# Eleven cache copies of a decoder step, moved from between the page loads to one place behind the last page step

## The chip, the cores and the metric

The kernel runs on all 8 cores of one Trainium2 chip. Each core computes its own share (128 of 1024 prompt tokens and one of eight sample sequences); the cores exchange nothing. The metric is the device time in microseconds of the slowest core. Before the change the median of three runs is 592.16 us (591.2 to 593.58).

## The reference, cut to what matters

One layer of a hybrid decoder: RMSNorm, one input projection for two attention branches, their merge, an output projection, then a SwiGLU FFN. Branch A is a differential attention; for a sample sequence it runs over 4096 past tokens kept in pages of 128. Branch B is a dilated window attention in three groups, whose state is the last 128, 512 or 2048 rows of keys and values. The part that the change touches is the new state of branch B for the sample sequence: the old rows, moved on by the eight new tokens.

```
def dilated_attn_sample(q, k, v, buf, dil):
    t = q.shape[1]                                   # 8 new tokens
    kc = jnp.concatenate([buf[:, :, 0], k], axis=1)
    vc = jnp.concatenate([buf[:, :, 1], v], axis=1)
    ...
    new_buf = jnp.stack([kc[:, t:], vc[:, t:]], axis=2)   # old rows 8.. and the new ones
    return o, lse, new_buf
```

Per core the old rows that stay are 120, 504 and 2040 rows of 512 floats. They are copied from DRAM to DRAM, and nothing in the kernel reads the copies. The new rows are stored apart.

## The kernel before

Each engine runs its own list of instructions, and semaphores tie them together. TensorE's order is one list of steps made by `prompt_schedule()`: products of the projection in sections (`k`, `v`, `q`; lines 968, 978, 998), attention of the prompt (`score` L1023, `turn_a` L1051, `values` L1060), and between them the steps of the sample sequence over its pages.

**The page loop.** The 32 pages go in 16 duos. Each duo has a `d_score` step (keys, TensorE line 1077) and a `d_values` step (values, line 1096); the 32 such steps in TensorE's order are the list `duos`. POOL (GpSimd) loads the pages: for step number l it waits until step l - 2 is done, since there are two page buffers, and issues two indirect DMAs of 512 KB (line 880). After steps 10 to 20 POOL also issues one copy of old state rows each (line 887), eleven in all, at most 256 rows per copy. A copy is cut in 16 equal contiguous pieces. All of POOL's DMAs are in one queue, q0 in the profile. Each copy adds 16 to the semaphore `s_shift`, for which SP waits at the very end of the kernel (line 136).

**SP's queue.** All other loads are issued by SP, in q1, in the order of its program: the weights of the projection sections (line 729) into buffers as they come free. Once the last section's last product is done (a wait on TensorE) SP issues the gate phase's loads: ring units 4 to 7 (line 810), the window keys `b_kT` (line 814, 1664 KB), ring units 8 to 11; then, when four gates are done, the window values (line 820, 1664 KB) and the core's own x (lines 821 and 822, 544 KB, the second with rows of 32 bytes); then ring units 12 and on, each when the gate eight before it is done. The ring has eight slots of 512 KB; units 0 to 3 have been loaded ahead into other buffers.

**The gate phase.** TensorE's steps of `finish()` are in a fixed order: the 16 gates (line 1109, one unit each), the last attention units, the window scores that read `b_kT` (line 1130), the window values (line 1155). A gate waits for its unit's semaphore. Then come the merge and the FFN in `merge_and_ffn`: up, out (L1885), gate/up (L1905) and down (L1921) products, whose weights come through the same ring (issued in line 1844).

Of the kernel before, what the change touches and what calls it, by code (L numbers as in the profile page):

```python
# [28 lines left out]
DEC_B, DEC_T = 8, 8  # L29
# [368 lines left out]

SHIFT_ROWS = 256
SHIFTS = [(g, at, min(SHIFT_ROWS, w - DEC_T - at)) for g, w in enumerate(WIN) for at in range(0, w - DEC_T, SHIFT_ROWS)]  # L400
SHIFT_AFTER = 10
OPENING = 16


# [9 lines left out]
def prompt(nc, d, sb, ps, sem, keep, s_shift, s_out, block):  # L414
# [7 lines left out]
    with ctx:  # L422
# [8 lines left out]
        with ExitStack() as early:  # L431
# [3 lines left out]
                ("b_peak", 8))  # L435
        b_pT, b_sc, b_o, b_same, b_best, b_peak = (sb(ctx, name, [P, w])[:, :] for name, w in late)
        sb(ctx, "b_rest", [P, 2 * KT * CW - sum(w for _, w in late)])
        LAST_SEEN = DB_SEEN - 3 * 512
        SLICES = 4
# [108 lines left out]
        s_z = sem("p_product")  # L548
# [54 lines left out]
        def split_of(kind, section):  # L603
            return SPLIT_ORDER.index((kind, section))
# [11 lines left out]
        def product(*step):  # L616

            return products.index(step) + 1
# [99 lines left out]
        duos = [s for s in products if s[0] in ("d_score", "d_values") and s[1] < D_STEPS]  # L718
# [113 lines left out]
        @block.gpsimd  # L832
        def _(pool):
            nc.gpsimd.memset(keep["eps"][:, :], EPS).then_inc(s_set, 1)
            nc.gpsimd.memset(keep["ones"][:, :], 1.0).then_inc(s_set, 1)
            nc.gpsimd.memset(xg[:, :, OWN:OWN_PAD], 0.0).then_inc(s_set, 1)
            nc.gpsimd.memset(total_dec[:, :], 0.0).then_inc(s_set, 1)
            nc.gpsimd.memset(angles[:, :, 0:E], 1.0).then_inc(s_spread, 1)
            nc.gpsimd.memset(angles[:, :, E:2 * E], 0.0).then_inc(s_spread, 1)
            nc.gpsimd.memset(keep["qsA"][:, :, :], 0.0).then_inc(s_set, 1)  # L840
            nc.gpsimd.memset(keep["qsB"][:, :, :, :], 0.0).then_inc(s_set, 1)
            nc.gpsimd.memset(keep["kTnB"][:, :, :, :], 0.0).then_inc(s_set, 1)
            nc.gpsimd.memset(keep["vnA"][:, :], 0.0).then_inc(s_set, 1)
            nc.gpsimd.memset(keep["vnB"][:, :], 0.0).then_inc(s_set, 1)

            pool.wait_ge(s_gain, 16)
            for k in range(KT):
                pool.wait_ge(s_x[k], 16)
                nc.gpsimd.tensor_scalar(xg[:, k, P:OWN], x_in[k][:, SEQ:TOK], gain[:, k:k + 1], None, ALU.mult)
                nc.gpsimd.tensor_scalar(xg[:, k, 0:P], x_in[k][:, 0:P], gain[:, k:k + 1], None, ALU.mult).then_inc(s_xg, 1)  # L850
            pool.wait_ge(s_rt, 32)
            pool.wait_ge(s_spread, 2)
            for c, src in enumerate(rope):
                nc.gpsimd.tensor_copy(angles[:, :, c * E:c * E + ROT], src).then_inc(s_spread, 1)
            pool.wait_ge(s_rstd, 1)
            pool.dma_start(rstd_near[0:P // 4, :], rstd[3 * P // 4:P, 1:5]).then_inc(s_near, 16)
            pool.dma_start(rstd_near[P // 4:P, :], rstd[0:3 * P // 4, 2:6]).then_inc(s_near, 16)
            pool.wait_ge(s_z, product("v", 0, 2))
            pool.dma_start(table[:, :], d["page_table"].to_broadcast([P, PAGES])).then_inc(s_lam_in, 16)
            pool.dma_start(part[:, :], d["c_part"]).then_inc(s_lam_in, 16)  # L860
            for j in range(2):
                pool.dma_start(lq[:, j, :], d[f"lambda_q{j + 1}"].to_broadcast([P, E])).then_inc(s_lam_in, 16)
                pool.dma_start(lk[:, j, :], d[f"lambda_k{j + 1}"].to_broadcast([P, E])).then_inc(s_lam_in, 16)

            pool.wait_ge(s_idx, 3)
            pool.wait_ge(s_lo, KT)
            pool.wait_ge(s_xg, KT)
            pool.wait_ge(s_sq, KT)
            for l, step in enumerate(duos):
                if l == 0:  # L870
                    pool.wait_ge(s_z, product("q", 3, 1))
                elif l == 1:
                    pool.wait_ge(s_wlo, SLICES * (split_of(VALUE, 1) + 1))
                    pool.wait_ge(s_z, product("v", 1, 0))
                else:
                    pool.wait_ge(s_z, product(*duos[l - RING_A]))
                src = d["cache_k"] if step[0] == "d_score" else d["cache_v"]
                for j in range(DUO):
                    g = step[1] * DUO + j
                    pool.indirect_dma_start(pages[l % RING_A][:, j, :], None, src[:, :],  # L880
                                            bass.IndirectOffsetOnAxis(rows[:, g:g + 1], 0)).then_inc(s_page[l % RING_A], 16)
                if SHIFT_AFTER <= l < SHIFT_AFTER + len(SHIFTS):

                    g, first, rows_moved = SHIFTS[l - SHIFT_AFTER]
                    src = d[f"state_win{g}"][DEC_T + first:DEC_T + first + rows_moved, :]
                    dst = d[f"old_win{g}_sample"][first:first + rows_moved, :]
                    pool.dma_start(dst.rearrange("w n -> (w n)").rearrange("(a m) -> a m", a=16),
                                   src.rearrange("w n -> (w n)").rearrange("(a m) -> a m", a=16)).then_inc(s_shift, 16)

        FIRST = len(pieces_of(0))  # L890

# [295 lines left out]
        def _(act):  # L1187
# [36 lines left out]
            for step in order:  # L1224
# [10 lines left out]
                elif kind == "first_out":  # L1235
                    act.wait_ge(s_first, 1)
                    act.wait_ge(s_wlo, 2 * SLICES)
                    for p in range(2 * FIRST):
                        _, cols, dst = key_piece(0, p)
                        nc.scalar.activation(dst, banks[:, p * 512:p * 512 + cols.stop - cols.start],  # L1240
                                             ACT.Copy).then_inc(s_firste, 1)
# [13 lines left out]
                elif kind == "k":  # L1255
                    act.wait_ge(s_z, j + 1)
                    free = last_unit_before(n)
                    if i == 0 and free is not None:
                        before = sections_before(n)
                        act.wait_ge(s_s, free + 1)  # L1260
                        act.wait_ge(s_turn, max(turn("turn_k", s, 0) for s in before))
                        act.wait_ge(s_new, max(copy_of("new_k", s, 0) for s in before))
                    _, cols, dst = key_piece(n, i)
                    nc.scalar.activation(dst, z[:, 0:cols.stop - cols.start], ACT.Copy).then_inc(s_evac, 1)  # L1264
                elif kind == "v":
# [954 lines left out]
```

## Time and profile before

| | us |
|---|---|
| median of 3 runs | 592.16 |
| the profiled execution, its own time | 593.7 |
| its span on core 0, the slowest | 591.9 |
| spans of the 8 cores | 586.3 to 591.9 |
| TensorE (PE) matmul busy | 569.9 (96%) |
| PE weight load busy | 517.9 (87%) |
| VectorE, ScalarE, POOL busy | 272.9, 198.5, 92.0 |
| SP's DMA queue q1 | 83.30 MB, 42.6% of 16 engines |
| POOL's DMA queue q0 | 39.17 MB, 21.5% |

All times are us from the start of the span. PE is TensorE, PEld its weight loads, SPq the issuing part of SP; a line such as L880 is a line of the kernel. A window's row holds its start and end, its length, the busy us and (x) instructions of PE, PEld, DVE, ACT and POOL, the granted share of the TensorE clock, the mean busy share of the 16 DMA engines, and the GB/s that they moved. Timelines and chains give start and duration, the line, the operation with output <- input, and in brackets the idle time before it and what ended it. Busy time of an engine does not say what it costs; what matters is where TensorE has to wait.

### The profile page before, as it was taken

To read this page: it belongs to the slowest core of one execution; us is meant where nothing else is said; L and a number is where in the kernel's file an instruction comes from. 1 tells how busy PE (TensorE), PEld (TensorE's weight loads), DVE (VectorE), ACT (ScalarE), POOL (GpSimd) and SP (SyncE) were. 2 spreads that over 40 slices of the span, in tenths; PEclk is the share of its full clock that TensorE was granted. 3 is DMA by queue.
4 is the path that set the end of the run, shared out by engine and by line. 5 is a ranking of instruction groups with operands and counts; after the bars stand their busy time and mean duration, and the time that the engine had idled before them with its cause. 6 is when DMAs were issued, how large, how long until landed. Compare 5 with 4: busy or idle time off the path is not lost.

```text
span 591.9 us, 11717 instructions; the slowest of 8 cores (586.3 to 591.9 us)
## 1 busy us (share of the span) xinstructions
PE 569.9 (96%) x4761; PEld 517.9 (87%) x4761; DVE 272.9 (46%) x700; ACT 198.5 (34%) x454; POOL 92.0 (16%) x116
## 2 busy tenths in 40 slices
PE   6899999899999999999999999999999999999994
PEld 6899989788897978888888888888889999999994
DVE  2686996514554246542574344654562722221002
ACT  3884434423422334342343333334344210001110
POOL 3700220121222233232122221000000000000000
PEclk9999999999999999999999999999999999999998
DMA  8998526642637767685555534069967688888970
GB/s 217 297 320 288 155 69 183 215 143 72 231 100 242 227 196 211 216 239 157 209 157 170 192 123 162 21 188 341 303 203 262 202 281 281 289 279 280 310 254 38
DMA packets 35221, 123.21 MB, mean 208 GB/s; under 512 B 6000, under 2 KB 10000, under 8 KB 32176
## 3 DMA queue, kind: packets, MB, share of 16 engines
q1 hardware_dynamic: 25344, 83.30, 42.6%
q0 software_dynamic: 9824, 39.17, 21.5%
q8 instruction: 38, 0.62, 0.4%
q14 instruction: 15, 0.12, 0.1%
HBM read 119.94 MB, written 7.96 MB: 216 GB/s over the span
## 4 chain that ended last, share of the span: by engine, by line
PE 85%; DVE 5%; DMA 4%; ACT 3%; issue 2%; SPq 1%; DVEq 0%; ACTq 0%
PE p_z L998 18%; PE p_z L978 16%; PE m_b L1905 13%; PE m_b L1921 7%; PE p_z L1109 5%; PE p_t L1060 4%; DMA p_kT<-w_sections 4%; PE p_z L968 4%; PE p_scores L1023 3%; PE m_b L1885 2%; PE p_z L1077 2%; PE p_z L1096 2%; PE p_t L1051 1%; PE p_z L992 1%; PE p_scores L1041 1%
## 5 line engine op out<-in xcount | busy, mean ns | idle before, releaser
L998 PE MATMUL p_z<-p_whi,h_hi 128*128 128x256 f32 x328 | 95.6, 292 | 0.6 <-ACT p_val L1285 0.5
L998 PE MATMUL p_z<-p_wlo,h_hi 128*128 128x256 f32 x328 | 92.0, 280 | 0.0
L998 PE MATMUL p_z<-p_whi,h_lo 128*128 128x256 f32 x328 | 91.9, 280 | 0.0
L1905 PE MATMUL m_b<-m_h,ring 128*128 128x136 f32 x672 | 78.2, 279 | 0.0
L1905 PEld LDWEIGHTS m_b<-m_h,ring 128*128 128x128 f32 x672 | 78.0, 190 | 0.0
L978 PE MATMUL p_z<-h_hi,p_whi 128*128 128x344 f32 (+1 forms) x224 | 73.0, 326 | 0.0
L978 PE MATMUL p_z<-h_hi,p_wlo 128*128 128x344 f32 (+1 forms) x224 | 70.4, 314 | 0.0
L978 PE MATMUL p_z<-h_lo,p_whi 128*128 128x344 f32 (+1 forms) x224 | 70.4, 314 | 0.0
L998 PEld LDWEIGHTS p_z<-p_whi,h_hi 128*128 128x128 f32 x328 | 61.8, 188 | 8.7 <-ACT p_val L1285 5.0
L998 PEld LDWEIGHTS p_z<-p_wlo,h_hi 128*128 128x128 f32 x328 | 61.8, 188 | 0.0
L998 PEld LDWEIGHTS p_z<-p_whi,h_lo 128*128 128x128 f32 x328 | 61.8, 188 | 0.0
L880 POOL DMA_INDIRECT p_pages<-cache_k,p_rows x32 | 31.3, 979 | 147.0 <-PE p_z L1077 129.1
L978 PEld LDWEIGHTS p_z<-h_hi,p_whi 128*128 128x128 f32 x224 | 42.2, 188 | 5.6 <-issue 4.1
L880 POOL DMA_INDIRECT p_pages<-cache_v,p_rows x32 | 31.9, 996 | 80.0 <-PE p_z L1096 42.1
L978 PEld LDWEIGHTS p_z<-h_hi,p_wlo 128*128 128x128 f32 x224 | 42.2, 189 | 0.0
L978 PEld LDWEIGHTS p_z<-h_lo,p_whi 128*128 128x128 f32 x224 | 42.2, 188 | 0.0
L1921 PE MATMUL m_b<-m_hid,ring 128*128 128x136 f32 x352 | 40.9, 279 | 0.0
L1921 PEld LDWEIGHTS m_b<-m_hid,ring 128*128 128x128 f32 x352 | 40.8, 190 | 0.0
L1285 ACT ACTIVATE p_val<-p_z,p_rstd 128x256 f32<-128x256 f32 x37 | 17.4, 471 | 46.3 <-PE p_z L998 46.2
L1392 DVE TENSOR_TENSOR p_wlo<-p_raw,p_whi 128x512 fp32r<-128x512 f32 x36 | 24.3, 690 | 15.7 <-ACT p_whi L1201 15.1
L1264 ACT ACTIVATE p_kT<-p_z 128x344 f32<-128x344 f32 (+1 forms) x28 | 12.4, 444 | 54.2 <-PE p_z L978 54.2
L1961 ACT ACTIVATE m_silu<-m_gate 128x136 f32<-128x136 f32 x22 | 7.0, 316 | 64.3 <-DVE m_gate L2049 64.2
(313 smaller groups left out, 912.3 us busy)
## 6 DMA issues: line engine op xcount, KB each, us to landing
ring<-w_own SPq DMA_DIRECT2D x90, 512.0 KB, 5.1
p_raw<-w_sections SPq DMA_DIRECT2D x13, 1024.0 KB
old_win_sample<-state_win POOLq DMA_DIRECT2D x8, 512.0 KB
p_kT<-w_sections SPq DMA_DIRECT2D x3, 1024.0 KB, 11.0
p_pages<-xT SPq DMA_DIRECT2D x4, 516.0 KB, 16.0
p_prob<-w_sections SPq DMA_DIRECT2D x2, 1024.0 KB, 7.6
p_pages<-w_sections SPq DMA_DIRECT2D x2, 1024.0 KB, 9.0
p_raw<-w_own SPq DMA_DIRECT2D x4, 512.0 KB, 5.3
```

The lines of the kernel that those rows point to most:

```text
L880: pool.indirect_dma_start(pages[l % RING_A][:, j, :], None, src[:, :], bass.IndirectOffsetOnAxis(rows[:, g:g + 1], 0)).then_inc(s_page[l % ...
L968: mm = nc.tensor.matmul(z[:, 0:OWN], raw(l)[:, k, i * P:(i + 1) * P], xg[:, k, 0:OWN], start=(k == 0), stop=(k == KT - 1))
L978: mm = nc.tensor.matmul(z[:, 0:cols.stop - cols.start], a[:, k, half * P:(half + 1) * P], b[:, k, cols], start=(k == 0 and part_ == 0), st ...
L998: mm = nc.tensor.matmul(z[:, 0:CW], a[:, k, tok], b[:, k, :], start=(k == 0 and part_ == 0), stop=(k == KT - 1 and part_ == 2))
L1023: mm = nc.tensor.matmul(scores[:, c, b * P:(b + 4) * P], qT[half, h, 0:P], key_tiles(NG + h // 2, h % 2, half, b, 4), start=True, stop=True)
L1060: mm = nc.tensor.matmul(t[:, 0, :], aT[:, b, :], val[buf][:, at, half * P:(half + 1) * P], start=(b == 0), stop=(b == blocks_of(n) - 1))
L1109: mm = nc.tensor.matmul(z[:, 0:OWN], w[:, k * P:(k + 1) * P], h_own[:, k, 0:OWN], start=(k == 0), stop=(k == KT - 1))
L1264: nc.scalar.activation(dst, z[:, 0:cols.stop - cols.start], ACT.Copy).then_inc(s_evac, 1)
L1285: nc.scalar.activation(val[buf][:, at, :], z[:, 0:CW], ACT.Copy, scale=rstd_of(tiles_of(n)[i])).then_inc(s_evac, 1)
L1392: nc.vector.tensor_tensor(w_lo[:, ks, :], raw(l)[:, ks, :], w_hi[:, ks, :].bitcast(F32), ALU.subtract).then_inc(s_wlo, 1)
L1905: mm = nc.tensor.matmul(out, w[:, k * P:(k + 1) * P], h2[:, k, :], start=(k == 0), stop=(k == KT - 1))
L1921: mm = nc.tensor.matmul(out, w[:, k * P:(k + 1) * P], hid[:, f, :], start=(f == 0), stop=(f == FB - 1))
```

## The change

The constant `SHIFT_AFTER` goes, and so does the branch in POOL's page loop. Behind the loop POOL waits for the product of the last step of `duos` (`d_values` of duo 15) and then issues the same eleven copies one after the other, on the same queue and with the same pieces.

```
-SHIFT_AFTER = 10
 ...
             for l, step in enumerate(duos):
                 ...
-                if SHIFT_AFTER <= l < SHIFT_AFTER + len(SHIFTS):
-
-                    g, first, rows_moved = SHIFTS[l - SHIFT_AFTER]
-                    src = d[f"state_win{g}"][DEC_T + first:DEC_T + first + rows_moved, :]
-                    dst = d[f"old_win{g}_sample"][first:first + rows_moved, :]
-                    pool.dma_start(dst.rearrange("w n -> (w n)").rearrange("(a m) -> a m", a=16),
-                                   src.rearrange("w n -> (w n)").rearrange("(a m) -> a m", a=16)).then_inc(s_shift, 16)
+            pool.wait_ge(s_z, product(*duos[-1]))
+            for g, first, rows_moved in SHIFTS:
+                src = d[f"state_win{g}"][DEC_T + first:DEC_T + first + rows_moved, :]
+                dst = d[f"old_win{g}_sample"][first:first + rows_moved, :]
+                pool.dma_start(dst.rearrange("w n -> (w n)").rearrange("(a m) -> a m", a=16),
+                               src.rearrange("w n -> (w n)").rearrange("(a m) -> a m", a=16)).then_inc(s_shift, 16)
```

## Rows read from the trace of the kernel before

**Rows 1.** Windows of core 0: page loop, gate phase, FFN.
```profile
180.00:275.00 95.00, 93.82 (x755) 81.36 (x754) 42.06 (x102) 32.80 (x73) 27.48 (x33) 1.00 0.74 227
275.00:370.00 95.00, 93.97 (x795) 79.43 (x795) 45.92 (x115) 33.59 (x77) 22.00 (x22) 1.00 0.49 159
390.00:391.00 1.00, 1.00 (x10) 0.16 (x8) 1.00 (x6) 0.00 (x0) 0.00 (x0) 1.00 0.35 37
393.00:407.00 14.00, 14.00 (x114) 12.60 (x114) 5.54 (x14) 5.34 (x12) 0.00 (x0) 1.00 1.00 316
419.00:427.00 8.00, 8.00 (x80) 6.73 (x78) 4.39 (x9) 2.97 (x7) 0.00 (x0) 1.00 1.02 379
500.00:580.00 80.00, 80.00 (x693) 80.00 (x692) 12.61 (x42) 9.12 (x28) 0.00 (x0) 1.00 0.81 272
```

**Rows 2.** The copies by their tile: ns min/median/max, first and last start us.
```profile
L887 POOL DMA_DIRECT2D old_win_sample<-state_win x11: 552/555/566, 181.5 to 267.3; - x11
```

**Rows 3.** Timeline of POOL: start, duration, a page load, and its wait before.
```profile
210.25 0.97 POOL L880 DMA_INDIRECT p_pages<-cache_k,p_rows  x1 [10.84 <-PE p_z L1077]
```

**Rows 4.** DMA issues of the whole trace: the copies, their number and size.
```profile
old_win_sample<-state_win POOLq DMA_DIRECT2D x8, 512.0 KB
...
old_win_sample<-state_win POOLq DMA_DIRECT2D x2, 496.0 KB
...
old_win_sample<-state_win POOLq DMA_DIRECT2D x1, 240.0 KB
```

**Rows 5.** Timeline of TensorE: last value duo, first use of b_kT, ring unit 12.
```profile
384.48 1.07 PE L1096 MATMUL p_z<-p_pages,p_dkeep 128*32 128x256 f32 x16
...
409.27 1.06 PE L1130 MATMUL p_z<-b_kT,qsB 128*32 128x512 f32 x10
...
427.38 2.10 PE L1109 MATMUL p_z<-xg,ring 128*128 128x136 f32 x16
```

**Rows 6.** Timeline of SP's queue in the gate phase: start and time to issue.
```profile
391.37 0.45 SPq L814 DMA_DIRECT2D b_kT<-win_kT  x1
...
400.63 11.10 SPq L822 DMA_DIRECT2D x_own<-xT  x1
411.77 3.37 SPq L810 DMA_DIRECT2D ring<-w_own  x1
```

**Rows 7.** DMA issues at 391.4 and 411.7 us; last column us to landing.
```profile
b_kT<-win_kT SPq DMA_DIRECT2D x1, 1664.0 KB, 12.9
...
ring<-w_own SPq DMA_DIRECT2D x1, 512.0 KB, 7.7
```

**Rows 8.** Chain of waits, 180 to 350 us: the same score step in three sections.
```profile
188.44 1.92 PE p_scores L1023 x8
...
256.84 1.92 PE p_scores L1023 x8
...
324.92 1.92 PE p_scores L1023 x8
```

**Rows 9.** Windows of core 0 behind a page issue.
```profile
210.25:212.75 2.50, 2.50 (x24) 0.80 (x20) 1.34 (x4) 0.75 (x3) 2.19 (x3) 1.00 0.00 0
212.75:214.00 1.25, 1.25 (x12) 1.22 (x9) 1.25 (x3) 0.39 (x1) 0.45 (x2) 1.00 0.83 206
```

**Rows 10.** The window 262 to 270 us of every core: first and last of eight.
```profile
262.00:270.00 8.00, 8.00 (x62) 7.19 (x62) 2.29 (x6) 4.20 (x11) 3.31 (x5) 1.00 1.00 247
...
262.00:270.00 8.00, 8.00 (x56) 7.96 (x55) 2.34 (x5) 1.83 (x4) 1.55 (x3) 1.00 1.11 284
```

**Rows 11.** SP's issue at 254.5 us; DMA queues from 255.5 to 258.5: packets, MB, share.
```profile
254.52 0.35 SPq L729 DMA_DIRECT2D p_raw<-w_sections  x1
...
q0 software_dynamic: 199, 1.10, 119.8%
```

**Rows 12.** TensorE's timeline and core 0's window around its wait ahead of 117.46 us.
```profile
117.46 1.01 PE L1051 MATMUL p_t<-ident,p_prob 128*128 128x128 f32 x4 [1.87 <-DVE p_st L1580]
...
116.00:120.00 4.00, 2.54 (x20) 1.23 (x20) 0.49 (x3) 3.26 (x10) 0.00 (x0) 0.70 0.00 1
```

## Prediction

> **What bounds the kernel now.** I read the windows by stretch first [rows 1]. In both 95 us stretches of the page loop TensorE is busy 93.82 and 93.97 us, and from 500 us on it is busy 80.00 of 80.00. TensorE sets the time; nothing else is ever waited for long. The same rows show where the DMA engines stand. In the page stretch with the copies they are busy 74% and move 227 GB/s, in the next one, without them, 49% and 159 GB/s. In the slice 390 to 391 their share is 0.35, so the gate phase's loads begin to flow at about 390.5, and then the engines are full: 316 GB/s at a share of 1.00 from 393 to 407, 379 at 1.02 from 419 to 427. In the FFN they still move 272 GB/s at 0.81. So the kernel has a quiet place for copies, where they now stand, and a crowded one, the head of the gate phase. I then looked at who asks for data in the crowded place, when it lands and when TensorE uses it [rows 5 to 7], because the change puts 5.5 MB there.
>
> **What the change does, and what it costs.** Eleven POOL instructions of 0.55 to 0.57 us each, the first at 181.5 and the last at 267.3 us [rows 2], go out of the page loop and come back behind a wait for the product of the last value duo. They are 8 x 512 + 2 x 496 + 240 KB = 5328 KB = 5.46 MB, read from and written to DRAM [rows 4].
>
> *The page loop, what is removed.* On POOL the copies cost 11 x 0.56 = 6.2 us, all beside TensorE: POOL is idle most of the loop (27.48 busy us of 95, [rows 1]). What could be won is TensorE's wait for pages or weights that came late behind a copy. The same score step recurs at 188.44, 256.84 and 324.92 us [rows 8]: the period with nearly all the copies is 68.40 us, the next, with one or none, 68.08. That is 0.32 us, and I take a gain of 0.3. The two ends: nothing, and 1.2 us, since TensorE idles only 95 - 93.82 = 1.18 us in the whole stretch.
>
> *The new wait.* TensorE runs the last value duo at 384.48 for 1.07 us [rows 5], so POOL goes on at about 385.6. Its last page load must have landed for that product, and behind the wait POOL's list holds only the copies: the wait itself delays nobody. The kernel's end waits for the copies too, but 5.46 MB started at 386 are over long before 590 us even at a tenth of what the engines move.
>
> *The copies in their new place.* POOL issues one per 0.56 us, from 385.6 to 391.7. A POOL issue reaches the DMA engines some 2.5 us later: behind the page load issued at 210.25 [rows 3] the engines move nothing until 212.75 and are then at 0.83 [rows 9]. Copies are POOL issues too, so the first moves at about 388.1 to 388.3. SP issues four ring units ahead of the window keys b_kT at 391.37, then four more, the window values and own x [rows 6]; SP's first data flows at 390.5 [rows 1]. The head start of the copies is 2.2 us.
>
> How fast do they go? No row shows copies alone for long. The nearest is 262 to 270 us, with two copies among page loads, where all cores are at the engines' limit: 247 GB/s on core 0, 284 on core 7, a mean of 267 over the eight [rows 10]. I take 267. The ends are 379, the best rate of plain loads [rows 1], and 158, half of 316, if each copied byte costs a read and a write of the memory that the ring loads share.
>
> Who goes first? At 254.52 SP issued a weight load, and from 255.5 to 258.5 the engines moved 1.10 MB in 199 packets, all of POOL's queue and none of SP's [rows 11]. The SP load waited until the pages and the copy issued before it were through. So I take service in order of arrival, by whole transfers, not a fair mix of small packets.
>
> Sum: 5.46 MB less 2.2 us x 267 = 0.59 leaves 4.87 MB, or 18.2 us, put in front of loads that already fill the engines. Against it stands what each load has in hand [rows 5 to 7]:
> - b_kT lands at 391.37 + 12.9 = 404.3 and is used at 409.27: 5.0 in hand. SP's data flows about 1 to 2 us behind its issue, so the copies that arrive before b_kT are those issued up to 389.7: eight, 3.90 MB; less 0.59, at 267, that is 12.4 us. Late by 7.4.
> - Unit 12 is issued at 411.77, because the load of own x before it, whose rows are tiny, holds SP for 11.10 us; it lands 7.7 later at 419.5 and is used at 427.38: 7.9 in hand. All eleven copies are before it, 18.2 us. Late by 10.3.
> The units and the window values between these two have as much in hand or more, with eight to eleven copies before them.
>
> These are one lateness, not two: once TensorE has lost 7.4 us at b_kT, unit 12 adds only 2.9. The path loses 10.3 us. What is late next: nothing much, since TensorE eats 272 GB/s at its full pace (the FFN's rate) and the engines give 316 to 379 [rows 1]: the ring fills again.
>
> *The clock.* A stall of 7 us is long enough to lose TensorE's full clock: a wait of 1.87 us ahead of 117.46 is followed by a granted clock of 0.70 over 116 to 120 [rows 12], that is, 2.4 of 4 us at the lower level of 1.2 GHz, half speed, at least 1.2 us of work lost. Here the slow stretch would follow the stall at b_kT, and most of it hides in the lateness of unit 12. I take 0 and keep 1.2 for the range.
>
> Total: -0.3 + 10.3 = +10.0 us. The profiled execution is 591.9 us of span and 1.8 around it, 593.7, 1.5 above the median shown, 592.16; made against its own time the sum gives 603.7, against the median 602.2. **I predict 602 us.** With the rate at 379: 5.46 / 0.379 = 14.4, less 2.2 and 7.9, is 4.3, so 596.2. With 158: the head start is 0.35 MB, 5.11 / 0.158 = 32.3, less 7.9, is 24.4, with the clock's 1.2 and the gain of 0.3 that makes 617.5.
>
> **The rivals.**
> *Nothing is late (not slower).* The SP queue keeps its rate and the copies take what is left. For that SP's loads must land by their uses: up to b_kT 4 x 0.524 + 1.704 = 3.80 MB in the 18.8 us from 390.5 to 409.27, 203 GB/s; up to unit 12 nine units, b_kT, 1.70 of window values and 0.56 of own x, 8.7 MB in 36.9 us, 235 GB/s. It decides at three quarters of the 316. Above that the copies trickle at 80 GB/s until past 455 us, beside a ring with up to eight units in hand, and TensorE never stops: 592.2 - 0.3 = 591.9, and with the whole 1.2 us of gain 591.0. For it: each of the 16 pieces of a copy is one long transfer, and an engine may give SP's queue many turns against one of those. Against it: [rows 11], and the engines have no quarter to spare before 427 us [rows 1].
>
> *Memory counts twice.* Each copied byte is a read and a write, and all eight cores reach this place within a few us of each other, while in the page loop the copies are small and apart. The price is the 158 GB/s case, 617.5 us. Against it: with two copies of 0.5 MB among the pages the eight cores still move 267 GB/s on average, far above 158 [rows 10]. For it: the ring loads are held at 316 with every engine busy, so something behind the engines already limits them.
> The Trainium skill (HBM Reference, Specifications (TRN2)) gives about 358 GB/s of memory per core when both cores of a pair stream. By that rule a copy moves at 179 GB/s and takes 30.5 us; less 2.2 and 7.9 it would be late by 20.4 and the kernel at some 612. The trace neither confirms nor excludes it: 316 and 379 lie on both sides of 358, and no row has long copies on all cores.
>
> *Partly late.* The copies slip in with a share well under half, or go at the 379 rate: 593.5 to 597 us.
>
> **How the numbers follow.** The case forecast, copies served by arrival at 220 to 379 GB/s, 597 to 608 us: 0.58. Memory twice, 608 and more: 0.16. Partly late: 0.09. Nothing late: 0.17. What this kernel's measurement can tell from no change is 0.5%, 3 us, so the bounds are 589.2 and 595.1. Faster needs more than the whole idle time of the page stretch: 0.04. Same: 0.13 of the case in which nothing is late and 0.05 of the partly late, 0.18. Slower: 0.78. The range leaves out a tenth at either end: 593 to 614.
>
> **What would show it.** In the profile after: eleven POOL issues in a row from about 385.6 and none in 181 to 268; the DMA share near 1 from 388 to about 440; b_kT landing at 412 or later, and TensorE waiting on a DMA at b_kT's products (L1130) or at a ring unit (L1109), 8 to 12 us in sum, where it now never waits for one; a granted clock under 1 behind that wait; the score period of 68.40 down to 68.1. The FFN's products should take what they took. I am wrong if SP's loads land as before beside the copies (then the service order is the failed step), or if b_kT is late by 15 us or more (then the rate is), or if TensorE stalls again in the FFN, for which I take nothing.

## The result, and the profile after

| | before | after |
|---|---|---|
| median, us | 592.16 | 618.86 (5 runs: four of 617.41 to 621.49, one of 642.16) |
| ratio, without the run of 642.16 | | 1.046, 95% interval 1.043 to 1.049 |
| span of the slowest core | 591.9 | 616.3 |
| TensorE busy | 569.9 (96%) | 576.1 (93%) |

The kernel is 4.6% slower, 27 us. The forecast was 602 with a range to 614. Executions like that of 642.16, in which some cores had a lower clock than the others, are left out of every time and ratio that follows.

The page of after, TensorE, its clock, the DMA engines in 40 slices of 15.4 us, and its matmuls:
```profile
PE 576.1 (93%) x4761; PEld 523.9 (85%) x4761; DVE 273.1 (44%) x700; ACT 199.0 (32%) x454; POOL 90.4 (15%) x116
...
PE   7999999999999999999999999635999999999995
...
PEclk8999999999999999999999999959899999999998
DMA  8999446524647344625464442989997688888980
...
L1903 PE MATMUL m_b<-m_h,ring 128*128 128x136 f32 x672 | 78.2, 279 | 0.0
...
L1107 PE MATMUL p_z<-xg,ring 128*128 128x136 f32 x192 | 27.4, 304 | 16.8 <-DMA ring<-w_own 16.7
```
The gates' products have 16.8 us of idle time before them, and a mean of 304 ns where the FFN's like products take 279. The damage is in three slices, from 385 to 431 us: a 6, a 3 and a 5 where the kernel before has nines, and the clock's digit falls to 5 in the second of them.

The waits of TensorE from 375 us on (us in total, times, longest):
```profile
PE p_z L1107 <- DMA ring<-w_own: 16.7, 2, 15.7
PE p_z L1128 <- DMA b_kT<-win_kT: 5.6, 1, 5.6
```
In the kernel before TensorE waits for no DMA from 375 us on. Its timeline there has two lines that are needed beside those of [rows 5], the first gate on ring unit 4 and a later gate, and SP issues ring units 4 to 7 so:
```profile
398.84 2.02 PE L1109 MATMUL p_z<-xg,ring 128*128 128x136 f32 x16
...
413.94 2.02 PE L1109 MATMUL p_z<-xg,ring 128*128 128x136 f32 x16
```
```profile
388.61 2.72 SPq L810 DMA_DIRECT2D ring<-w_own  x4
```
The timelines after, TensorE and then POOL and SP (start, duration, in brackets the idle time before):
```profile
380.20 1.07 PE L1094 MATMUL p_z<-p_pages,p_dkeep 128*32 128x256 f32 x16
...
387.05 7.68 PE L1107 MATMUL p_z<-xg,p_raw 128*128 128x136 f32 x64
...
410.45 3.97 PE L1107 MATMUL p_z<-xg,ring 128*128 128x136 f32 x16 [15.72 <-DMA ring<-w_own]
421.04 3.94 PE L1107 MATMUL p_z<-xg,ring 128*128 128x136 f32 x32 [1.02 <-DMA ring<-w_own]
430.61 1.93 PE L1128 MATMUL p_z<-b_kT,qsB 128*32 128x512 f32 x10 [5.62 <-DMA b_kT<-win_kT]
438.16 2.02 PE L1107 MATMUL p_z<-xg,ring 128*128 128x136 f32 x16
```
```profile
381.60 5.39 POOL L885 DMA_DIRECT2D old_win_sample<-state_win  x11 [19.24 <-PE p_z L1094]
...
384.33 3.84 SPq L809 DMA_DIRECT2D ring<-w_own  x4
388.21 0.88 SPq L813 DMA_DIRECT2D b_kT<-win_kT  x1
```
From the last page product to the end of core 0 it was 591.9 - 384.48 = 207.4 us [rows 5]; now it is 616.3 - 380.2 = 236.1, 28.7 more. (The product itself came 4.3 us sooner than in the profile before. On the other seven cores before it came at 378.91 to 381.59, so this is core 0 of that one execution, and no gain.) The waits are 22.3 of the 28.7. The other 6.2 is TensorE's busy time, 576.1 against 569.9: the first ring gate takes 3.97 us for 16 products, which at the full clock take 2.02 (438.16). 22.3 + 6.2 = 28.5.

Which of the two waits sets the end? The chain that ended last, followed back, does not pass through the first one. It has a single DMA between SP's issue and the window scores:
```profile
388.21 42.26 DMA b_kT<-win_kT
```
On cores 1, 3, 5 and 7 it is the same, with 42.0 to 42.6 us. In the kernel before, this load landed after 12.9 us [rows 7]. From the last page product to the use of b_kT it was 409.27 - 384.48 = 24.8 us, and is now 430.61 - 380.20 = 50.4: 25.6 more. From there to the later gate it was 413.94 - 409.27 = 4.7, and is now 438.16 - 430.61 = 7.6: 2.9 more, at the lower clock. That is the 28.5 once more, by the path: had unit 4 come in time, TensorE would only have waited longer for b_kT.

Windows of core 0 after (columns as in [rows 1]):
```profile
180.00:275.00 95.00, 94.15 (x758) 80.70 (x758) 42.17 (x103) 32.40 (x73) 19.85 (x21) 1.00 0.49 161
...
394.00:408.00 14.00, 0.73 (x7) 0.52 (x5) 1.34 (x2) 0.29 (x1) 0.00 (x0) 0.68 0.96 188
408.00:418.00 10.00, 7.55 (x33) 6.02 (x33) 0.00 (x0) 1.48 (x3) 0.00 (x0) 0.60 0.96 188
420.00:436.00 16.00, 9.36 (x69) 7.32 (x69) 2.96 (x10) 3.88 (x8) 0.00 (x0) 0.80 1.00 313
...
400.00:416.00 16.00, 5.55 (x24) 5.30 (x24) 0.00 (x0) 0.88 (x2) 0.00 (x0) 0.50 0.86 165
431.00:436.00 5.00, 5.00 (x36) 3.16 (x29) 0.40 (x3) 0.94 (x2) 0.00 (x0) 0.50 1.01 319
```
From 394 to 418 us the engines are as busy as ever (0.96) and move 188 GB/s; once the copies are through they move 313. The page stretch is quiet now, 161 instead of 227 GB/s, and wins 94.15 - 93.82 = 0.33 us. The clock is at its lower level, 0.50, in two stretches, the one within and behind the first wait, the other behind the last. Who has the engines, by queue (packets, MB, share of 16 engines), 394 to 408, then 408 to 418:
```profile
q0 software_dynamic: 128, 2.10, 77.6%
q1 hardware_dynamic: 128, 0.52, 18.1%
...
q0 software_dynamic: 96, 1.56, 78.6%
q1 hardware_dynamic: 96, 0.33, 17.2%
```
Here is most of the case in four rows. The copies (q0) go at 2.10 / 14 = 150 GB/s, and SP's loads (q1), which TensorE waits for, at 37. The packets of the two queues are equal in number, 128 and 128, 96 and 96; their bytes are as four to one. (Four to one and not eight, as 32 KB against 4 would be: from 394 to 408 us 64 packets are under 512 bytes, and 2.10 MB are 64 pieces of 32 KB, so half of q0's packets are small ones.) Before 394 it was different. For 386 to 393 us this is all:
```profile
q0 software_dynamic: 64, 1.03, 87.3%
```
SP had issued unit 4 at 384.33, and nothing of it moved for almost 10 us; in the kernel before its first data came 1.9 us behind the issue (388.61, 390.5). No run here settles why.

### The profile page after: what moved, and what is told of

Same layout as the page of the kernel before. It is cut to its first block, busy times and chain, and to the rows that moved or that the text cites. A ratio compares the mean times of both kernels' runs of the same rounds, so it can differ in the third digit from the quotient of the medians.

```text
span 616.3 us, 11717 instructions; the slowest of 8 cores (613.1 to 616.3 us)
## 1 busy us (share of the span) xinstructions
PE 576.1 (93%) x4761; PEld 523.9 (85%) x4761; DVE 273.1 (44%) x700; ACT 199.0 (32%) x454; POOL 90.4 (15%) x116
## 4 chain that ended last, share of the span: by engine, by line
PE 77%; DMA 10%; DVE 5%; ACT 3%; issue 2%; SPq 2%; DVEq 0%; ACTq 0%
PE p_z L996 17%; PE p_z L976 15%; PE m_b L1903 13%; DMA b_kT<-win_kT 7%; PE m_b L1919 7%; DMA p_kT<-w_sections 4%; PE p_t L1058 3%; PE p_z L966 3%; PE p_z L1107 3%; PE m_b L1883 2%; PE p_z L1094 2%; PE p_z L1075 2%; PE p_scores L1021 2%; PE p_t L1049 1%; PE p_z L990 1%
## 5 line engine op out<-in xcount | busy, mean ns | idle before, releaser
L1903 PE MATMUL m_b<-m_h,ring 128*128 128x136 f32 x672 | 78.2, 279 | 0.0
L1107 PE MATMUL p_z<-xg,ring 128*128 128x136 f32 x192 | 27.4, 304 | 16.8 <-DMA ring<-w_own 16.7
L1107 PEld LDWEIGHTS p_z<-xg,ring 128*128 128x128 f32 x192 | 25.8, 210 | 19.2 <-issue 19.1
L1563 DVE CUSTOM_DVE_ANT_0 p_prob<-p_scores,p_mask 128x1024 f32<-128x1024 f32 x16 | 19.0, 1222 | 30.5 <-PE p_scores L1021 30.5
```

Source lines behind the costliest of these rows:

```text
L1107: mm = nc.tensor.matmul(z[:, 0:OWN], w[:, k * P:(k + 1) * P], h_own[:, k, 0:OWN], start=(k == 0), stop=(k == KT - 1))
L1563: nc.vector.tensor_tensor_reduce(prob[:, cols], banks[:, cols], mask[:, 0:w], 1.0, NEG, ALU.add, ALU.max, s[:, MAX + c:MAX + c + 1]).then_ ...
L1903: mm = nc.tensor.matmul(out, w[:, k * P:(k + 1) * P], h2[:, k, :], start=(k == 0), stop=(k == KT - 1))
```

## The experiments

The theory after the result, in two parts: *memory*, a copied byte is a read and a write, and 335 to 345 GB/s of both together (2 x 150 + 37; 2 x 156 + 33) is what a core gets while all run; *turns*, once both queues flow, the engines serve them in turn, and a queue of big pieces gets most of the bytes. The rivals: it is the crowded place alone; it is the engines' rate for DRAM to DRAM; it is the removal from the page loop.

**Nothing copied.** Lines 881 to 886 of after and the final wait for them are left out, so the old rows are not written.

> Leaves out all eleven copies and the end's wait for them, so the old rows are not written. It prices the copies in both places. Theory M (behind the page steps the copies move at about 160 GB/s and hold back SP's loads; in the page loop they are beside TensorE's work): about 591.6 us, 0.3 to 0.8 below before, and 27 below after. Rival P (the page loop itself paid for the copies and the move hid a gain): 588 or less.

Measured 591.2 us, ratio 0.999 (0.9975 to 1.0002). In the page loop the copies cost some 0.7 us, 1.5 at most, and the interval holds nothing too. No place for them could have won more, and the kernel before cannot be beaten measurably by moving them.

**Issued behind the last page load, without the wait.**
```
-            pool.wait_ge(s_z, product(*duos[-1]))
```


> The changed kernel without the wait for the last value duo: the eleven copies are issued right behind the last page load, some 18 us earlier, into a stretch in which the DMA engines move 90 GB/s. Theory M (34 us of copying, whatever lies in it delays SP's loads): the copies end about 18 us sooner, at about 400 instead of 418, and the loss of 26.7 falls by about as much, to 6 to 10 us: 598 to 602. Rival Q (the queue of POOL is served first however long it is, and any backlog at 385 costs the whole stall): above 608.

Measured 602.0, 603.2 and 606.7, ratio 1.019 (1.015 to 1.022). That is just above the 598 to 602 of theory M, and far from rival Q's 608 and more. Core 2 (599.4), the window from 368 to 384 us, and the queues from 386 to 398:
```profile
368.00:384.00 16.00, 15.68 (x153) 14.50 (x151) 8.43 (x27) 5.00 (x18) 0.00 (x0) 1.00 0.98 164
```
```profile
q0 software_dynamic: 109, 1.80, 86.6%
q1 hardware_dynamic: 108, 0.09, 2.2%
```
All copies were issued by 367.3, so for 16 us they had the engines to themselves, and went at 164 GB/s with the engines 98% busy. 20 us of head start, and the loss falls from 27 to 11. TensorE waits 9.9 us at the first ring gate and not at b_kT. Where q1 moves small rows its packets again match q0's, 108 to 109, and it gets 5% of the bytes. On core 3 they don't in the same window, 356 of q1 to 89 of q0, by 4 to 1; it is not settled why.

**Pieces of 4 KB.** The copy's 16 pieces are written as 60, 124 or 128 pieces of 4 KB in the instruction.

> The changed kernel with each copy cut in pieces of 4 KB instead of 16 pieces of up to 32 KB; same bytes, same place. Theory T (an engine takes turns between the queues and a turn is a piece, so a 32 KB piece of a copy stands against 4 KB or two of the ring): SP's loads now get half to two thirds, ring unit 4 lands 10 us or more sooner than after, copies last 50 us or more, and the loss falls to 15 to 20 us, 607 to 612, since the memory's work is the same. Rival F (the queues are served in order of arrival): unit 4 lands as late as after, 617 to 620.

Measured 619.9 and 620.6, waits of 18.1 and 5.0 us. The DMA rows tell why this decides nothing: over 394 to 408 us q0 again has 2.13 MB in 131 packets, 16 KB on average with the small ones counted, four times the 4 KB asked for. The pieces are contiguous, and were moved in the old sizes. It was to test the turns and did not.

**Copies of 64 rows**, each piece 8 KB. They are 42, not the 43 of the expectation.
```
-SHIFT_ROWS = 256
+SHIFT_ROWS = 64
```


> The changed kernel with 43 copies of at most 64 rows (128 KB) instead of eleven of 256 rows; same bytes, same place. Theory T2 (the engines take turns between the queues by whole transfers, a copy's share of 32 KB per engine against 8 KB of the ring): the ring gets about half the bytes beside them, unit 4 lands 10 us or more sooner, and the whole is 3 to 8 us faster than after, 611 to 616. Rival S (the share is fixed by something else, such as one queue's depth in the memory): ring loads at 20% beside the copies as in after, first ring product at about 410, 617 to 620.

One run: 617.5. The queues on core 1 from 398 to 418 us, SP's issue of the tiny rows, and TensorE's waits:
```profile
q1 hardware_dynamic: 440, 2.79, 54.6%
q0 software_dynamic: 437, 1.79, 39.0%
```
```profile
397.25 42.31 SPq L821 DMA_DIRECT2D x_own<-xT  x1
```
```profile
PE p_z L1128 <- DMA b_kT<-win_kT: 10.2, 1, 10.2
PE p_z L1107 <- DMA ring<-w_own: 7.1, 4, 2.5
PE p_z L1153 <- DMA p_raw<-win_v: 2.7, 1, 2.7
```
Packets are equal once more, 440 and 437, and now q1 has the larger share of bytes (a part of its packets is also larger than 4 KB here). The turn is one of packets, and their size decides who gets the engines. It does not hold in every window: from 386 to 393 us q1 has 242 packets and q0 126, two to one. The Trainium skill (DMA: Bandwidth & Descriptors, Queues, rings and completion order) says that an engine goes round its queues and takes a whole packet, typically 9 to 17 descriptors, before it switches. The going round agrees. The size does not: nine or more of the ring's 4 KB pieces for each 32 KB piece of a copy would have given q1 half of the engines in the kernel after, and it had 17 to 18%. The first ring gate comes 15 us sooner, at 395, and b_kT's use comes at 416.0 instead of 430.61. So the shares are as theory T2 has them, but its time, 611 to 616, is missed, and 617.5 lies in the range of rival S, whose shares are wrong. What is won at the head is lost behind it. The waits are 20.0 us in all, and the load of own x, whose tiny rows now take turns with copies that last until 440, holds SP for 42.31 us (18.94 after, 11.10 before), so that the next ring unit is issued only at 439.6. The same memory work still has to be done while TensorE needs 272 GB/s. So fair turns alone do not help.

**On one core only**, the other seven idle.

> The changed kernel launched on one core alone, so only one core's share is computed. Theory M (the copies behind the page steps move at 160 GB/s because all eight cores copy at once and share the memory): alone the copies move at 300 GB/s or more, are over about 18 us after they begin, and the core's span is under 600. Rival E (a run of copies is slow by itself, in this core's own DMA engines): 160 GB/s again, 34 us, a span of 612 or more.

One run: 590.9 us, as theory M has it. The windows 378 to 384 (copies alone) and 385 to 394 (copies and ring), and the queues of the second:
```profile
378.00:384.00 6.00, 6.00 (x47) 4.19 (x46) 5.06 (x17) 1.14 (x3) 3.43 (x8) 1.00 1.01 350
385.00:394.00 9.00, 4.21 (x38) 4.04 (x36) 1.67 (x3) 2.99 (x7) 0.00 (x0) 0.89 0.99 339
```
```profile
q0 software_dynamic: 148, 2.52, 78.6%
q1 hardware_dynamic: 145, 0.53, 20.1%
```
The same engines and the same instructions copy at 350 GB/s when no other core runs. What slows the copies is shared by cores and lies behind the engines. The turns are the same, 148 to 145 packets. TensorE waits once, 4.8 us, for the ring. (The kernel before was not run on one core, so the time by itself is no measure of what the change costs there.)

**On two neighbouring cores.**

> The changed kernel with two of the eight cores at work. What is asked is who shares the memory that slowed the copies: on eight cores they moved at 145 to 171 GB/s per core while alone, on one core at 311 to 358. Theory P (two neighbouring cores share it): the copies move at 150 to 180 GB/s again, the first ring gate waits 10 us or more, the time is 605 to 620 us. Theory C (the limit is shared by the chip, or by more than these two cores): 280 to 358 GB/s as on one core, copies over by about 400, a wait of 5 us or less, 590 to 594 us.

Measured 637.9, outside the 605 to 620 of theory P; but the granted clock was 0.81 from 100 to 200 us already, long before the copies, so the time does not answer the question. The rates do, and the first ring gate waits 16.0 us. Windows of core 1, copies alone, then with the ring, and the queues of the second:
```profile
406.00:414.00 8.00, 8.00 (x69) 6.73 (x66) 4.36 (x14) 3.03 (x7) 1.55 (x4) 1.00 0.94 154
416.00:436.00 20.00, 4.74 (x26) 4.60 (x27) 0.00 (x0) 0.72 (x2) 0.00 (x0) 0.57 0.95 183
```
```profile
q0 software_dynamic: 182, 3.02, 77.9%
q1 hardware_dynamic: 174, 0.65, 17.1%
```
154 and 151 GB/s for the copies, as on eight cores. Two neighbours are enough: they share the memory, and the other six do not matter. One core alone moves 2 x 350 = 700 GB/s of reads and writes, each of two 2 x 151 + 33 = 335. The Trainium skill (HBM Reference, Specifications (TRN2)) puts the bandwidth of a pair of cores at about 716 GB/s and so about 358 per core when both stream; added up over reads and writes these runs come near both, with 700 and 335.

**Reads alone, writes alone.** In the place of the copies eleven loads of as many bytes from DRAM to the page buffers, at most four on their way; and eleven stores from these buffers to the old rows. Neither leaves the right old rows.

> In the copies' place eleven loads of the same sizes from DRAM into the free page buffers on POOL's queue, at most four in flight; the old rows are not written, VectorE and ScalarE wait for the loads before the merge. Theory M (each copied byte is a read and a write of shared memory): the loads move at 300 GB/s or more, are over within 18 us, and the loss against before is 6 to 12 us: 598 to 604. Rival B (5.5 MB more on the engines cost this whatever they are): 612 or more.

> In the copies' place eleven stores of the same sizes from the page buffers to the outputs' rows (their values are those of pages, not the old rows), on POOL's queue. Theory M with reads and writes alike: 300 GB/s or more, 598 to 604. Rival W (writes to memory are what is slow): 160 GB/s, 34 us, 612 or more.

600.2 and 603.2 us, both within the 598 to 604 of theory M. For 386 to 390 us, windows of core 5 with the reads and of core 7 with the writes:
```profile
386.00:390.00 4.00, 4.00 (x31) 2.38 (x28) 4.00 (x12) 0.39 (x1) 0.92 (x2) 1.00 0.99 295
```
```profile
386.00:390.00 4.00, 4.00 (x30) 2.19 (x29) 3.17 (x11) 0.86 (x2) 3.90 (x8) 1.00 0.99 283
```
Either half goes at about 290 GB/s and costs 8 to 12 us; together in a copy they go at half of that and cost 27. This is the direct evidence that a copied byte counts twice. (Reads and writes both move in 4 KB pieces here, and of the reads at most four are on their way, which gives SP's queue more of the turns; so their 8 and 12 us may be less than each half costs in a copy. The rates don't hang on the size of the pieces: the 32 KB pieces went at 350 GB/s on one core alone.)

**One by one through the FFN**, a copy behind every fifth product.

> The copies are taken out of POOL's place behind the pages and issued one by one in the output and FFN phase, one per five products of 1.9 us, from the first output product on. Theory M: each copy holds SP's loads back for about 3 us, less than the eight ring slots hold in hand (some 15 us), and the engines have 316 against the 272 that the products eat: within 2 us of before, 591 to 594. Rival L (any copy beside the ring loads costs TensorE its 3 us, since the ring is never full): 11 x 2 to 3 us more, 612 to 622.

Measured 604.2, ratio 1.022 (1.017 to 1.027); both theories' numbers missed. Core 5's window of 140 us and its waits in it:
```profile
440.00:580.00 140.00, 129.75 (x1078) 127.29 (x1079) 33.50 (x95) 21.06 (x63) 5.47 (x11) 0.99 0.94 280
```
```profile
PE m_b L1907 <- DMA ring<-w_own: 6.8, 7, 1.7
PE m_b L1923 <- DMA ring<-w_own: 2.4, 1, 2.4
```
Eight small waits, none long. The copies are 5.46 MB / 140 = 39 GB/s of the 280, so the memory gives 280 + 39 = 319, near its limit, and the ring falls behind by a little at each copy.

**All together, in the FFN and in the page loop.** In the first the eleven copies stand behind the fifth gate/up product of the FFN; the second is the kernel before with `if l == SHIFT_AFTER` (l counts from 0) and the loop over all copies inside it.

> All eleven copies in a row, behind the fourth product of the FFN, instead of behind the last page product. The FFN's own loads take 272 GB/s at a share of 0.81 for 150 us. Theory W (what is paid is memory work that finds no room: 5.46 MB counted twice, wherever the engines are already full): as dear as the copies spread over the FFN, which took 604.2, so 601 to 608, with one long wait for the ring of 8 to 15 us. Theory B (a bunch costs more than spread copies, by the turns that the weight loads lose to a queue of waiting copies): as in the gate phase, 612 to 620. Theory H (the head of the gate phase is dear only because its ring is empty, and a full ring of eight units rides over the bunch): 592 to 597.

> All eleven copies in a row behind the tenth page step, so in the quiet place where the kernel before has them one by one. The page loads stand on the same queue, behind them. Theory O (one queue is served in order): the next page load lands only when 5.46 MB have gone at some 160 GB/s, 34 us later; with 8 to 17 us of pages in hand TensorE waits 17 to 26 us for a page, plus a few us at the lower clock: 610 to 622. Theory Q (place alone decides: the engines are half idle here, so the bunch finds room): 591 to 597.

618.6 twice for the first, and 614.1 and 615.3 for the second, beside 590.2 to 593.8 of the kernel before: the ranges of theory B and of theory O. The waits of core 0, FFN and page loop:
```profile
PE m_b L1907 <- DMA ring<-w_own: 21.1, 2, 14.5
```
```profile
PE p_z L1076 <- DMA p_pages<-cache_k,p_rows: 20.5, 1, 20.5
```
The full ring carries TensorE for the first 14 us from POOL's issue and no further (theory H falls), and in the quiet place, where eleven single copies cost 0.7 us, the bunch costs 23: the pages behind it on the same queue come only when it is through, one wait of 20.5 us. So a bunch costs 23 to 27 us in every place tried. In the page loop this is by the order within one queue, in the other two by the turns between two queues and the memory.

**One on its way**, in the place of the change.
```
-            for g, first, rows_moved in SHIFTS:
+            for n, (g, first, rows_moved) in enumerate(SHIFTS):
+                if n:
+                    pool.wait_ge(s_shift, 16 * n)
```


> The changed kernel, but each of the eleven copies is issued only when the one before it has landed, so one at most is on its way. Same bytes, same place, started at the same moment. Theory B (what is dear is the bunch: the weight loads queue behind up to eleven waiting copies, every memory byte of them goes first and TensorE stands still meanwhile): with one copy at a time the weight loads get most of the engines, the copies are over only by 440 to 480 us, TensorE waits in all 5 to 14 us instead of 22, and the time is 597 to 607 us. Theory W (the head of the gate phase has no room, so that 5.46 MB counted twice cost the same in whatever order they come): as the changed kernel, 615 to 620.

Measured 606.4, ratio 1.022 (1.016 to 1.029). Core 2 from 395 to 475 us, by queue, and its longest waits:
```profile
q1 hardware_dynamic: 5972, 16.57, 76.7%
q0 software_dynamic: 288, 4.69, 21.3%
```
```profile
PE p_z L1109 <- DMA ring<-w_own: 5.8, 1, 5.8
PE m_b L1885 <- DMA ring<-w_own: 3.4, 3, 1.9
```
The ring now has 77% of the engines and 16.57 / 80 = 207 GB/s, the copies 59. Half of the loss is gone, with the same bytes from the same moment: that half is the bunch. What remains, some 13 us, goes with the place, as in the FFN: 207 + 2 x 59 = 325 GB/s of memory, near its limit. One at a time in the page loop, where there is room, the copies cost 0.7. The prediction of 597 to 607 for theory B held, at its edge.

## Why the prediction was wrong

- *Right:* the page loop won 0.33 us (0.3 forecast; nothing copied at all wins some 0.7); the score period went from 68.40 to 252.91 - 184.84 = 68.07; the new wait delays nobody; TensorE waits at a ring unit and at b_kT; the FFN's products take what they took, 78.2 us, and are never late.
- *The rate, 267 GB/s.* The first step that failed, and the term that was mis-sized: 18.2 us of copies in front of the loads, where they took 34. The rate measured 150 to 164. The 267 was read from [rows 10], where the copies were a part of the traffic. On core 0 one copy moved in that window, its 16 large pieces between 266 and 268 us; the one issued at 267.26 had not begun by 270. My estimate, if it was one on every core: 0.52 MB in 8 us are 66 GB/s, which counted once more make the mean of 267 into 333, the same limit. So the row that was held against the rival speaks for it. The low end, 158, half of the 316 of [rows 1], was worked out rightly and given 0.16. The run on two cores, and reads and writes alone, bear out that rival and not the forecast. The prediction's own sign, b_kT late by 15 us or more, came true with 25.6.
- *Service by order of arrival, whole transfers* [rows 11]. In effect right for the first 10 us, then wrong. As in [rows 11], a load of SP's stood back for some us behind work of POOL's. But from 394 us on the two queues take turns, in equal numbers in the long windows after, and copies issued behind a load get ahead of it. The sum had eight copies ahead of b_kT; all eleven were through by 418 us, when q1 had moved 0.85 MB of the 3.80 that had to land with b_kT, and the rest came by 430.5 at 313 GB/s.
- *Where it is late.* The sum began at b_kT and priced none of the units 4 to 7, which are ahead of it. Unit 4 landed 5.0 us behind its issue, at 393.6, and was used at 398.84: 5.2 in hand, about as much as b_kT. It was 15.7 us late, the largest wait, though not the one that sets the end. That was b_kT, 25.6 late on the path, where the prediction had 7.4. Unit 12, which was to add 2.9, is not waited for.
- *The clock, taken as 0.* TensorE's busy time grew by 6.2 us, in two stretches. The prediction held that a slow stretch hides in the next lateness, and the first one does, ahead of b_kT. The second, behind b_kT, has no late load after it and costs 2.9 us (7.6 for 4.7). The 1.2 us kept for the range, from the wait of 1.87 us in [rows 12], was too little for it.
- *The end of 617.5* came within 1.4 us of the time, in part by luck: it has 24.4 of lateness at unit 12 where 25.6 were measured at b_kT, and 1.2 of clock where 2.9 were paid. Its rate was right, its order of service and its place were not.
- *"Nothing late next"* held: behind 436 us there are no waits for a DMA.

## What to carry to other kernels

For a copy from DRAM to DRAM count its bytes twice, add the loads beside it, and hold the sum against what the memory gives a core while its neighbour runs (320 to 345 GB/s here): in the page loop 227 and some 57 again for the copies is 284, and costs next to nothing; in the FFN 319 costs 13 us; a bunch takes the limit for some 34 us, and costs 23 to 27 in the three places tried. Here the cheap way was one copy at a time, spread over a stretch with room, with never several on a queue ahead of a load that is waited for. When a transfer moves into a full stretch, work out for every load there when it lands and when it is used: the first late one gives the longest wait, and the last late one sets the end.

## What the runs showed of the hardware that I had not expected

- Two DMA queues with a backlog get equal numbers of packets, not of bytes: 128 : 128, 96 : 96, 109 : 108, 440 : 437, 148 : 145 (182 : 174 on two cores). With copies of 512 KB that is 4 : 1 in bytes for the copies, with 128 KB it is 0.6 : 1. Two windows near the start of the loads differ, by 1 : 2 and 1 : 4 in q1's favour, and for almost 10 us before the first q1 got nothing.
- Writing a contiguous copy as 4 KB pieces does not make its packets small; making the copies smaller does.
- The waits of 22 us cost TensorE 6 us more of busy time behind them, at the lower clock (3.97 us for a gate of 2.02), and 2.9 us of that reached the kernel's time.
- A full ring of eight units, 4 MB, did not carry the FFN over 34 us of copies.
